# Attention over four heads at a time with half-array matmuls, and a gate stage split in two around it

## What was changed

Keys are stored once, head 0 in partitions 0 to 63 and head 1 in 64 to 127; the query columns are permuted so that heads h and 4+h share a tile of 128 partitions. Scores of four heads are one matmul of 64 rows and 512 columns; the exponential of the bias table, made once at the start, is multiplied into the probabilities on VectorE. V is the stationary operand (64 columns), a matmul with 64 columns of ones gives the denominators already spread over partitions, and ScalarE forms the reciprocal as Ln (with the sink as bias) and Exp. The transposes fall away, one of the two key projections too. Stage E is cut in two: E1 (second gate and pool branch) is interleaved with attention, E2 (first gate and attention branch) follows. The weight units are 28 instead of 31 per layer, and a slot is refilled only when all slots before it are done.

```diff
-            for grp_ in range(2):
-                for X, (kx, kxr, nk, btab, bres) in enumerate(...):
-                    S.op("pe", ... e.matmul(out=Sv, lhsT=ident[0:nk, 0:nk], rhs=btab[0:nk, grp_ * 4:(grp_ + 1) * 4, 0:n], start=True, stop=False), ...)
-                    for hh in range(4):
-                        S.op("pe", ... e.matmul(out=Sv[:, hh, :], lhsT=kx[:, grp_ * 2 + (h % 2), 0:nk], rhs=qT[:, h // 2, cs], ...), ...)
-                    S.op("act", ... out=PT[pbi][0:nk, X, grp_, :, 0:n], in_=Sv, func=ACTF.Exp, scale=0.125), ...)
+            for X, (kx, kxr, nk, eb) in enumerate(((kp, kpr, 128, ebA), (kc, kcr, n, ebB))):
+                for g in range(2):
+                    gs = slice(64 * g, 64 * g + 64)
+                    S.op("pe", ... e.matmul(out=Sv, lhsT=kx[gs, 0:nk], rhs=qT[gs, :, cs], start=True, stop=True), ...)
+                for g in range(2):
+                    pt = PT[pbi][0:nk, X, g, :, 0:n]
+                    S.op("act", ... e.activation(out=pt, in_=Sv, func=ACTF.Exp, scale=0.125), ...)
+                    S.op("dve", ... e.tensor_tensor(out=pt, in0=pt, in1=eb[0:nk, g * 4:(g + 1) * 4, 0:n], op=ALU.mult), ...)
...
-                for hh in range(4):
-                    S.op("pe", ... lhsT=PT[pbi][0:nkp, 0, grp_, hh, 0:n], rhs=vp[0:nkp, grp_, 0:65], start=True, stop=False), ...)
-                    S.op("pe", ... lhsT=PT[pbi][0:nkc, 1, grp_, hh, 0:n], rhs=vc[0:nkc, grp_, 0:65], start=False, stop=True), ...)
...
+            for (Tv, bk, lts) in ((Dv, bD, (ones, prev and cur)), (Ov, bO, (V, prev and cur))):
+                for X in range(2):
+                    for g in range(2):
+                        S.op("pe", ... e.matmul(out=Tv[gs], lhsT=lt[0:nk, gs] if isv else lt[0:nk, :], rhs=PT[pbi][0:nk, X, g, :, 0:n],
+                            start=(X == 0), stop=(X == 1)), ...)
+            for hh in range(4):
+                S.op("act", ... out=rv[:, hh * n:(hh + 1) * n], in_=psb[bD][...], func=ACTF.Ln, bias=esink[...], scale=1.0), ...)
+            S.op("act", ... e.activation(out=rv, in_=rv, func=ACTF.Exp, scale=-1.0), ...)
+            S.op("dve", ... out=aT[:, :, cs], in0=Ov, in1=rv..., op=ALU.mult), ...)
...
-            cjobs = [lambda g=g: k_job(g) for g in range(2)] + [lambda j=j: q_job(j) for j in range(4)]
+            cjobs = [k_job] + [lambda j=j: q_job(j) for j in range(4)]
...
-                stage_D(l, grp, W)
-                stage_E(l, grp, W)
+                stage_DE(l, grp, W)
...
+        def stage_DE(l, grp, W):
+            sc(0)
+            pool_proj(l, grp, W)
+            sc(1)
+            e1(0)
+            pvj(0); sc(2)
+            e1(1); e1(2)
+            pvj(1); sc(3)
+            e1(3); e1(4)
+            pvj(2)
+            e1(5); e1(6)
+            pvj(3)
+            e1(7)
+            for m in range(8):
+                stage_E2(l, grp, W, m)
```

More of the change, by code:

```diff
@@ L23 @@
 NCH = 44
[L24 to L27, removed]
+UNITS_PER_LAYER = 28
+PVL = 218
 class _Op:
@@ L187, in unit_sizes @@
 def unit_sizes():
-    sz = [4096, 3072, 4096, 512]
-    for _ in range(4):
-        sz += [4096, 2048]
+    sz = [4096, 2560, 4096]
+    sz += [4096] * 6
     sz += [4096, 4096]
@@ L194, in unit_sizes @@
     return sz
[L196 to L201, removed]
+U_Q, U_KVP, U_PIN = 0, 1, 2
+U_YB, U_G1 = 3, 4
+U_YA, U_G0 = 6, 7
+U_OUT = 9
+U_UP = 11
+U_DN = 22
 def build_nc(n_groups_limit=None):
@@ L258, in build_nc @@
         qT = sb("qT", [128, 4, 512], BF16)
[L259 to L262, removed]
+        kTw = sb("kTw", [128, 512], BF16)
+        kcar = [sb(f"kcar{l}", [128, 128], BF16) for l in range(2)]
+        ksam = sb("ksam", [128, TS], BF16)
+        kcache = [sb(f"kcache{l}", [128, 128], BF16) for l in range(2)]
         sq = [sb(f"sq{i}", [128, 512], BF16) for i in range(2)]
         srt = [sb(f"srt{i}", [128, 512], F32) for i in range(2)]
[L265 to L268, removed]
+        Vw = sb("Vw", [128, 4, 128], BF16)
+        Vcar = [sb(f"Vcar{l}", [128, 128], BF16) for l in range(2)]
+        Vsam = sb("Vsam", [128, 128], BF16)
+        Vcache = [sb(f"Vcache{l}", [128, 128], BF16) for l in range(2)]
+        one64 = sb("one64", [128, 64], BF16)
+        hv64 = sb("hv64", [128, 64], BF16)
         pinw = sb("pinw", [128, 4, 512], BF16)
@@ L275, in build_nc @@
         PT = [sb(f"PT{i}", [128, 2, 2, 4, 128], BF16) for i in range(2)]
-        atok = [sb(f"atok{i}", [128, 512], BF16) for i in range(2)]
-        den = sb("den", [128, 8], F32)
-        rden = sb("rden", [128, 8], F32)
+        rden = [sb(f"rden{i}", [128, 512], F32) for i in range(2)]
         aT = sb("aT", [128, 4, 512], BF16)
@@ L300, in build_nc @@
         wslot = [sb(f"wslot{i}", [128, UEL], BF16) for i in range(NSLOT)]
-        kn32 = {(h, l, g): sb(f"kn32{h}{l}{g}", [128, 128 if h == "p" else TS], F32)
-                for h in "ps" for l in range(2) for g in range(2)}
+        kn32 = {(h, l): sb(f"kn32{h}{l}", [128, 128 if h == "p" else TS], F32)
+                for h in "ps" for l in range(2)}
+        actF = actT[:].rearrange("p k t -> p (k t)").bitcast(F32)
+        t1v = [actF[:, m * 512:(m + 1) * 512] for m in range(8)]
+        t1r = [[f"actT{2 * m}", f"actT{2 * m + 1}"] for m in range(8)]
         v32 = {(h, l): sb(f"v32{h}{l}", [128, 128], F32) for h in "ps" for l in range(2)}
@@ L326, in build_nc @@
             const_load(nm, dst, src)
+        for X, (eb, src) in enumerate(((ebA, biasA_d), (ebB, biasB_d))):
+            stg = actF[:, X * 1024:(X + 1) * 1024]
+            rr = t1r[2 * X] + t1r[2 * X + 1]
+            S.dma("sp", lambda e, stg=stg, src=src: e.dma_start(out=stg, in_=src.rearrange("p h q -> p (h q)")),
+                  writes=rr, stream=f"ebst{X}")
+            S.op("act", lambda e, stg=stg, eb=eb: e.activation(out=eb[:].rearrange("p h q -> p (h q)"), in_=stg, func=ACTF.Exp),
+                 reads=rr, writes=[f"eb{X}"])
         def late_setup():
-          for (nm, dst, src) in (("tcur", tcur, tcur_d), ("tprev", tprev, tprev_d), ("tfirst", tfirst, tfirst_d),
-                                 ("biasA", biasA, biasA_d), ("biasB", biasB, biasB_d)):
+          for (nm, dst, src) in (("tcur", tcur, tcur_d), ("tprev", tprev, tprev_d), ("tfirst", tfirst, tfirst_d)):
               const_load(nm, dst, src)
@@ L347, in build_nc @@
         S.op("pool", lambda e: e.memset(epst[:], EPS), writes=["epst"])
[L348 to L354, removed]
+        S.op("pool", lambda e: e.memset(one64[:], 1.0), writes=["one64"])
+        S.op("dve", lambda e: e.tensor_copy(out=hv64[:], in_=hvt[:, 0:1].to_broadcast([128, 64])), reads=["hvt"], writes=["hv64"])
         for l in range(2):
-            S.op("act", lambda e, l=l: e.activation(out=esink[:, l * 8:(l + 1) * 8], in_=pvc(l, OFF_SK, 8), func=ACTF.Exp),
+            S.op("act", lambda e, l=l: e.activation(out=esink[:, l * 4:(l + 1) * 4], in_=pvc(l, OFF_SK, 4), func=ACTF.Exp),
                  reads=["pv"], writes=["esink"])
@@ L394, in done @@
             def done(self, u):
[L395 removed]
+                self.fin.add(u)
+                while self.nd in self.fin:
+                    self.nd += 1
+                    issue_load()
         for _ in range(NSLOT):
@@ L522, in q_job, with k_job @@
                     W.done(U_Q)
-            wkv, wkvr = W.get(U_KV)
-            wkvv = wkv[:, 0:3072].rearrange("p (k c) -> p k c", k=8)
+            wkv, wkvr = W.get(U_KVP)
+            wkvv = wkv[:, 0:2048].rearrange("p (k c) -> p k c", k=8)
             npr = grp["np"]
-            def k_job(g):
+            def k_job():
                 bk = pbank()
[L528 to L534, removed]
+                for k in range(8):
+                    S.op("pe", lambda e, k=k, bk=bk: e.matmul(out=psb[bk][:, 0:N], lhsT=wkvv[:, k, 0:128],
+                                                              rhs=xnT[:, k, 0:N], start=(k == 0), stop=(k == 7)),
+                         reads=[wkvr] + xres, writes=[f"ps{bk}"])
+                dests = [(0, npr * 128, kTw[:, 0:npr * 128], "kTw")]
                 for t in tiles:
                     if t["kind"] == "s":
-                        dests.append((t["col"], t["col"] + TS, ksam[0:64, 2 * g, :], f"ksam{g}", (0, 64)))
-                        dests.append((t["col"], t["col"] + TS, ksam[64:128, 2 * g + 1, :], f"ksam{g}", (64, 128)))
+                        dests.append((t["col"], t["col"] + TS, ksam[:, :], "ksam"))
                 for t in tiles:
@@ L547, in k_state_out @@
                 qk_flush()
[L548 to L555, removed]
+                for t in tiles:
+                    if t["kind"] == "s":
+                        S.dma("sp", lambda e: e.dma_start(out=kTs_o[l], in_=kn32[("s", l)][:, :]),
+                              reads=[f"kn32s{l}"], stream="misc_out", is_output=True)
+                    elif t["last"]:
+                        S.dma("sp", lambda e: e.dma_start(out=kTo_o[l], in_=kn32[("p", l)][:, :]),
```

(133 more changed lines are left out.)

211 lines of the change are left out of this document (42 added, 169 removed).

## The program it belongs to

```python
q, k, v, pin, gates = jnp.split(xn @ w_in, cuts, axis=-1)   # 512, 128, 128, 512, 2*1024
q = rms_norm(q.reshape(B, T, 8, 64), q_norm); k = rms_norm(k.reshape(B, T, 2, 64), k_norm)
scores = einsum('bcqkgd,bcskd->bckgqs', qc, kb) * 64**-0.5 + alibi_bias(rel)   # masked
p = exp(scores - m); denom = p.sum(-1) + exp(sinks_b - m)
a = einsum('bckgqs,bcskd->bcqkgd', p / denom, vb)
ya = a @ w_br_attn                                          # 512 -> 1024
yb = pl @ w_br_pool                                         # pl: the pooling mixer's output, 512 wide
g = sigmoid(gates + gate_bias)
x = x + (g[:, :, 0] * ya + g[:, :, 1] * yb) @ w_out
```

## The kernel as it stood

| | before |
|---|---|
| time, median of 3 runs (lowest to highest) | 4083.64 us (4083.36 to 4269.27) |
| time of the profiled execution | 4076.06 us |
| its span, slowest core (all cores) | 4074.5 us (4055.6 to 4074.5) |
| TensorE matmul busy | 3650.1 us (90%), 20812 matmuls |
| VectorE, ScalarE, GpSimd busy | 2321.6 (57%), 1887.2 (46%), 505.8 us (12%) |
| stretch 100 to 635 us (first group): TensorE busy | 303.4 us; DMA busy share 1.01 and 0.95 |
| stretch 635 to 1065 us (second group): TensorE busy | 416.0 of 430 us; granted clock 1.00; DMA busy share 0.40 |
| chain that ended last | PE 74%, DMA 12%, ACT 9%, issue 3% |

### Profiler output for the unedited kernel

The page is one execution under the profiler, slowest core; times in us unless marked ns, Lnnn a source line. Parts: engine busy times, 40 slices in busy tenths (PEclk is TensorE's granted clock), DMA queues, the critical chain, the costliest instruction groups (busy, mean ns, idle before and its releaser), DMA issues.

```text
span 4074.5 us, 64467 instructions; the slowest of 8 cores (4055.6 to 4074.5 us)
## 1 busy us (share of the span) xinstructions
PE 3650.1 (90%) x20812; PEld 1818.6 (45%) x20812; DVE 2321.6 (57%) x4421; ACT 1887.2 (46%) x3953; POOL 505.8 (12%) x552
## 2 busy tenths in 40 slices
PE   2666439999999999999999999999999999999999
PEld 1434324444444444444444444444444444444444
DVE  1372344748474756556564747484747565565647
ACT  2323224456354544544545444463545454455453
POOL 1000000202020201111020202020202011110102
PEclk9868669999999999999999999999999999999999
DMA  7999994333543444344434444335434443434343
GB/s 148 199 219 205 215 243 152 137 126 130 175 150 113 155 149 155 113 150 160 146 122 143 146 166 137 126 130 175 150 113 155 149 155 113 150 142 157 118 148 116
DMA packets 104074, 616.71 MB, mean 151 GB/s; under 512 B 13600, under 2 KB 17728, under 8 KB 42304
## 3 DMA queue, kind: packets, MB, share of 16 engines
q1 hardware_dynamic: 92688, 553.60, 38.4%
q0 software_dynamic: 11056, 58.99, 9.9%
HBM read 596.20 MB, written 75.55 MB: 165 GB/s over the span
## 4 chain that ended last, share of the span: by engine, by line
PE 74%; DMA 12%; ACT 9%; issue 3%; DVE 1%; ACTq 0%; SPq 0%; POOL 0%; DVEq 0%; POOLq 0%
PE psb L908 30%; PE psb L963 14%; PE psb L807 11%; DMA wslot<-wun 7%; DMA wsc<-wslot 3%; PE psb L590 3%; PE psb L818 3%; PE psb L812 3%; ACT xh L447 2%; ACT srt L495 2%; PE psb L530 1%; PE psb L867 1%; ACT srt L497 1%; ACT xh L453 1%; PE psb L725 1%
## 5 line engine op out<-in xcount | busy, mean ns | idle before, releaser
L908 PE MATMUL psb<-xnT,wslot 128*128 128x512 bf16 (+5 forms) x6624 | 1354.8, 370 | 87.9 <-DVE ug L923 29.4
L908 PEld LDWEIGHTS psb<-xnT,wslot 128*128 128x128 bf16 x6624 | 653.5, 103 | 782.1 <-issue 127.7
L931 POOL TENSOR_TENSOR actT<-ug,uv 128x512 bf16<-128x512 f32 x320 | 406.9, 1272 | 2927.7 <-ACT ug L929 1511.7
L963 PE MATMUL psb<-wslot,actT 128*128 128x512 bf16 (+1 forms) x2992 | 667.2, 384 | 56.6 <-DMA wslot<-wun 55.5
L929 ACT ACTIVATE ug<-ug 128x512 f32<-128x512 f32 (+2 forms) x396 | 238.4, 602 | 664.1 <-DVE ug L926 663.9
L845 DVE TENSOR_TENSOR xsl<-psb,xsl 128x512 f32<-128x512 f32 (+1 forms) x396 | 271.9, 690 | 417.8 <-PE psb L963 308.4
L807 PE MATMUL psb<-xnT,wslot 128*128 128x512 bf16 (+2 forms) x2304 | 493.8, 369 | 7.2 <-DMA wslot<-wun 6.8
L963 PEld LDWEIGHTS psb<-wslot,actT 128*128 128x128 bf16 (+1 forms) x2992 | 292.7, 98 | 416.7 <-issue 77.9
L447 ACT ACTIVATE xh<-xsl 128x1024 bf16<-128x1024 f32 (+1 forms) x141 | 147.7, 1047 | 605.6 <-DVE xsl L845 282.5
L827 DVE TENSOR_TENSOR s0b<-psb,s0b 128x512 f32<-128x512 f32 (+2 forms) x144 | 94.5, 656 | 458.8 <-PE psb L818 360.2
L920 DVE SCALAR_TENSOR_TENSOR ug<-psb,pv,ug 128x511 f32<-128x511 f32 (+3 forms) x440 | 292.2, 664 | 92.0 <-ACT histp L916 56.2
(11 more groups left out here) (133 smaller groups left out, 3593.2 us busy)
## 6 DMA issues: line engine op xcount, KB each, us to landing
wslot<-wsc SPq DMA_DIRECT2D x384, 1024.0 KB, 5.2
wslot<-wun POOLq DMA_DIRECT2D x48, 1024.0 KB, 33.0
wsc<-wslot SPq DMA_DIRECT2D x48, 1024.0 KB, 22.2
wslot<-wsc SPq DMA_DIRECT2D x80, 512.0 KB, 5.3
xsl<-xp SPq DMA_DIRECT2D x35, 512.0 KB, 4.5
yp<-xsl SPq DMA_DIRECT2D x32, 512.0 KB, 5.0
wslot<-wsc SPq DMA_DIRECT2D x16, 768.0 KB, 7.6
wslot<-wun POOLq DMA_DIRECT2D x10, 512.0 KB, 19.9
```

Of the source, the lines that this page charges most:

```text
L908: S.op("pe", lambda e, k=k, bk=bk, half=half, pi=pi, wuv=wuv, c0=c0, c1=c1: e.matmul(out=psb[bk][:, c0:c1], lhsT=wuv[:, k, half * 256 + pi ...
L931: S.op("dve" if (grp is groups[0] or j >= 20) else "pool", lambda e, ub=ub, j=j: e.tensor_tensor(out=actT[:, j, C0:N], in0=ug[ub][:, C0:N] ...
L963: S.op("pe", lambda e, kc=kc, bk=bk, cs=cs, n=n, wdv=wdv, cb=cb, k0=k0, k1=k1: e.matmul(out=psb[bk][0:n, 0:512], lhsT=actT[:, kc, cs], rhs ...
```

## A guess before measuring

TensorE was taken to bound the kernel except in the first group, where weight transfers do. Per pass 4.7 + 1.9 + 1.1 - 1.5 = 6.2 us, 99 us over 16 passes, gave 3985 us, range 3945 to 4070.

## Measured

The kernel now needs 2.0% more time.

| | before | after |
|---|---|---|
| time, median (lowest to highest) | 4176.46 us (4073.94 to 4663.44, 10 runs) | 4163.32 us (4157.75 to 4498.38, 9 runs) |
| ratio after to before, 95% interval | | 1.0200 (1.0187 to 1.0214) |
| time of the profiled execution | 4076.06 us | 4158.99 us |
| its span, slowest core | 4074.5 us | 4157.2 us |

The change made the kernel slower by 2.0%, some 82 us; that is clear of noise, though whether it is more or less than 2% is not. Both medians hold a few runs in which one die ran slower than the other; the ratio leaves those out, and is the number to go by.

The account below looks back on a forecast made before the run.

Parts of the forecast that it names:

- TensorE sets the time there.: Wherever the change acts, except in the first group, TensorE bounds the kernel; the sum is TensorE time in 16 passes.
- a wait that was 1.1 us before: TensorE's waiting for the transposed attention, about 1.1 us a pass (17.7 over 16), counted as saved.
- The halves run side by side: Attention on TensorE: paired halves take 6 slots, 1.3 us a tile, saving 1.17 us a tile, 4.7 a pass; chance 0.65.
- One key projection less, 1.9 us.: TensorE, each pass: one key projection and its norm matmul fall away, 1.73 + 0.21 us.
- About 10 us per pass of ScalarE is mostly hidden behind gate matmuls: Some eight more Exp/Sigmoid table loads a pass, 1.28 us each, mostly hidden; 1.5 us charged with late banks and array changes.
- The way to slower that was named: Halves in turn and half of ScalarE's 10 us reaching TensorE: 4 us more a pass, about 4145 us; over 2% slower 0.05.
- halves in turn: Attention on TensorE: the tile's 12 matmuls pass one after another, 2.6 us; 1.0 us gained a pass, 4068 us.
- Nothing in the first group.: In the first group weight transfers, not TensorE, bound the kernel; no gain was expected there.

## Looking back

### Why the prediction was wrong

The forecast was 3985 us, within 3945 to 4070, faster by over 2%; it came out slower by 2.0%, at 4163 us. **The main cause is ScalarE's queue:** interleaving the second gate with attention made it nine table loads a pass instead of one (a pass is one group through one layer; 16 lie behind the first group), beside four Ln and an Exp a tile, so that it, not TensorE, ended last between a pass's first scores and its output projection. That stretch took 977.0 us over the 16 passes, against 865.9 before. With the table changes alone taken out (Exp for Sigmoid in the interleaved gate, which only measures time) it took 828.0 us, and the kernel 4009.5 us, 154 us less, 1.9% faster than before the change.

- **TensorE sets the time there.** It did before; it did not after. TensorE stood 4.05 us per pass for the last tile's attention output, a wait that was 1.1 us before and that the forecast counted as gone.
- **The halves run side by side (given 0.65), 1.3 us a tile.** Held: a pair takes 0.22 us, a tile 1.52 us instead of 2.47. The 0.2 us over the estimate are changes of array mode, about 0.1 us each: two V matmuls start at 1738.51 and the scores at 1738.82, 0.31 us later where a pair takes 0.22. The Trainium skill, "TensorEngine Tiling (Array Packing)", Key Properties, says that changing the tiling mode drains TensorE; the trace agrees, at that price. One more such change stands ahead of each tile (four full matmuls at 1736.88, the next start 0.96 us later, where four take 0.86), so that four tiles gave some 3.4 us instead of the 4.7 predicted.
- **One key projection less, 1.9 us.** The matmuls went as forecast, but half of the gain was lost again: from the first key matmul to the first scores 17.68 us became 16.66, which without a new wait of 1.39 us would be 15.27. That wait, for the last query tile's norm, was not in the sum: a score matmul now reads all four query tiles at once.
- **"About 10 us per pass of ScalarE is mostly hidden behind gate matmuls", 1.5 us charged.** This is the step that failed. The loads were counted rightly (eight more, 10.3 us), but not added to the rest of ScalarE's queue and laid beside TensorE's: loads, four Ln, Exp, scores' Exp and Sigmoid. ScalarE had 34 us with only three gaps of 0.96 us, and the last Ln came some 5 us after its denominators. Taking the loads out was worth 9.3 us a pass, from first scores to output projection, not 1.5. That it is the queue's length, and not the switching itself, two runs show: with all loads kept and one Ln per tile instead of four, 4053.7 us; with eight of nine loads gone because attention came first and the gates after, still 4135.8 us, as ScalarE's work then lay uncovered. The Trainium skill, "ScalarE: Activation LUTs", section "Table sets: the hidden batching unit", advises to batch calls by set; the run with attention first, which does so, shows that batching alone gains only 27 us here if it leaves TensorE idle. The same page of the Trainium skill, section "What ACT_TABLE_LOAD costs", gives 1283 ns for a load and, with a drain, 2.66 us for every switch; the trace agrees on the load, 1283 ns each, and shows no time for a drain: from the end of one function (1761.40) to the start of the next (1762.71) a switch took 1.31 us.
- **No price for the clock.** An idle TensorE cost more than its idle time. After the 4.05 us wait the granted clock was 0.50 (1.2 GHz), and twelve matmuls took 5.03 us instead of 2.59. Filling the wait with matmuls that nobody reads kept the clock at 1.00 and took the time to 4123.3 us, 40 us less. Counted from start to start, the 9.43 us by which the pass in the trace was longer than with the loads out are 4.21 for the wait, 2.44 for the clock, and 2.78 for shorter waits, most of them for PSUM banks that ScalarE and VectorE had not emptied (0.61, 0.49, 0.41, 0.42 us idle; a matmul that waits also loses the overlap with the one before it, some 0.17 us each time).
- **The way to slower that was named**, at 0.05, was 4145 us: half of the loads' 10 us reaching TensorE, and halves in turn. It had the right engine, but nearly all of the loads' time reached TensorE, and with halves side by side. Its own 4145 us is only 1.5% above the time before, so no way to over 2% slower was priced.
- **Nothing in the first group.** Not settled. In the profiled executions the second group's first scores came at 615 us instead of 635 on the slowest core, 606 to 620 against 617 to 637 on the eight. But the run with matmuls put into the waits, whose first group is the same program, had them at 626 us (616 to 626), and the other runs at 620 to 634 on their slowest cores, so that about half of the 20 us is spread between executions. What 28 weight units for 31, or 611.6 MB moved for 616.7, are worth was not isolated.

With the loads out, the rest of the forecast can be read by itself. From the second group's first scores to the end that kernel took 3390.1 us, against 3439.1 before: 49 us over 16 passes, where 99 were forecast. By the ratio, 0.9807 of 4083.6 us, it is 79 us faster in all, of which some 16 us lie before those first scores; that leaves 63. So even with ScalarE's part taken away, half to two thirds of the gain came: the terms for the halves and for the key projection were too high as well.

### What to carry to other kernels

When two stages are interleaved to fill one engine, write down the queue of every other engine over the same stretch, in order and with table loads, and see which ends last; a term that is "hidden" in one queue is only hidden while that queue's sum is shorter. A shorter TensorE stage raises the demand on what it was covering. And a wait of TensorE is to be priced with the clock after it.

### What the runs showed of the hardware

- Two matmuls on different halves of the array are not bound to the program's order: with all of one head's four matmuls ahead of the other's, they still started in pairs across the heads (1743.430 and 1743.444, 1743.670 and 1743.684 us), and eight took 0.89 us.
- The clock held at 1.00 through TensorE waits of 1.10 us (before) and 1.44 us (one Ln per tile), and was 0.50 after the wait of 4.05 us, for 5 us. With attention first it was 0.55 in the 2 us after a wait of 1.48 us, a wait of 1.39 us and half-array matmuls having gone before; so no length of a wait that is safe can be read from these runs. Adding 288 matmuls in such waits made the kernel faster by 40 us.
